# Four of five transposed tiles by transposing DMA, the other transfers on GpSimd's queue

### What does this kernel compute?

```python
def rmsnorm(x, g):
    xf = x.astype(jnp.float32)
    y = xf * lax.rsqrt(jnp.mean(xf * xf, axis=-1, keepdims=True) + EPS)
    return (y * g.astype(jnp.float32)).astype(x.dtype)
...
def gla_chunked(q, k, v, log_a, s0, chunk):
    ...
    def step(state, inp):
        qi, ki, vi, ai = inp
        cum = jnp.cumsum(ai, axis=2)
        diff = cum[:, :, :, None, :] - cum[:, :, None, :, :]
        decay = jnp.exp(jnp.where(causal[:, :, None], diff, -jnp.inf))
        scores = jnp.einsum('bhtd,bhsd,bhtsd->bhts', qi, ki, decay)
        o_intra = jnp.einsum('bhts,bhsv->bhtv', scores, vi)
        o_inter = jnp.einsum('bhtd,bhdv->bhtv', qi * jnp.exp(cum), state)
        last = cum[:, :, -1:, :]
        k_dec = ki * jnp.exp(last - cum)
        new_state = jnp.exp(last[:, :, 0, :])[..., None] * state + jnp.einsum('bhsd,bhsv->bhdv', k_dec, vi)
        return new_state, o_intra + o_inter
...
def gla_mixer(h, s0, w_in, w_a_up, b_a_up, g_onorm, w_out):
    bsz, t, _ = h.shape
    proj = h @ w_in
    q, k, v, gate, a_low = jnp.split(
        proj, [GLA_KW, 2 * GLA_KW, 2 * GLA_KW + GLA_VW, 2 * GLA_KW + 2 * GLA_VW], axis=-1)
    ...
    gate_logit = (a_low @ w_a_up + b_a_up).astype(jnp.float32)
    log_a = (jax.nn.log_sigmoid(gate_logit) / GLA_GATE_TAU).reshape(bsz, t, GLA_HEADS, GLA_DK)
    o, s_new = gla_chunked(q, k, v, log_a, s0, math.gcd(t, GLA_CHUNK))
    o = rmsnorm(o, g_onorm).astype(h.dtype)
    o = o.reshape(bsz, t, GLA_VW) * jax.nn.silu(gate)
    return o @ w_out, s_new

def cmlp_mixer(h, w_in, ln_g, ln_b, w_spatial, b_spatial, w_out):
    bsz, t, _ = h.shape
    u, v, gate = jnp.split(h @ w_in, 3, axis=-1)
    v = layernorm(v, ln_g, ln_b)
    ...
    mixed = jnp.einsum('gts,bnsgd->bntgd', ws, vg) + bs.T[:, :, None]
    z = u * mixed.reshape(bsz, t, CMLP_WIDTH) * jax.nn.silu(gate)
    return z @ w_out, v
# trunk: per layer h = rmsnorm(x), x = x + mixer(h); at the end rmsnorm(x)
```

### What was edited?

The h and qk tiles of layer one and the h and z tiles of layer two are no longer transposed by TensorE: SyncE issues for each one transposing DMA from the row-major tile in SBUF to the transposed tile in SBUF, and the PSUM banks and the copies of these tiles fall away. The og tile (and the decode rows' own) stays with TensorE. Every other transfer moves to GpSimd, in the old order up to weight piece 19 of layer two; pieces 20 to 23 now come behind the store of the final state and the broadcast rows, and each store of y stands in GpSimd's loop.

```diff
+        def gla_hT(t):
+            sp.wait_ge(h_act, 4 * t + 4)
+            if t >= 2:
+                sp.wait_ge(g_pe, 2 * (t - 1))
+            sp.dma_start_transpose(out=hTA[t % 2][:, :, :], in_=hA[:, :]).then_inc(hT_in[t % 2], 16)
+
+        def gla_qkT(t):
+            sp.wait_ge(qk_dve, 2 * t + 2)
+            if t >= 1:
+                sp.wait_ge(qkt_dve, 3 * (t - 1) + 2)
+            sp.dma_start_transpose(out=qkT[:, :, :], in_=qk[t % 2][:, :]).then_inc(qkT_in, 16)
+
+        gla_hT(0)
+        for s in range(NT + 1):
+            if s > 0:
+                gla_qkT(s - 1)
+            if s + 1 < NT:
+                gla_hT(s + 1)
+
+        def mlp_hT(t):
+            sp.wait_ge(h2_act, 2 * t + 2)
+            if t == 2:
+                sp.wait_ge(gg_pe, 2)
+                sp.wait_ge(u0_pe, 2)
+            if t > 2:
+                sp.wait_ge(u_pe, 2 * (t - 2))
+            sp.dma_start_transpose(out=hTB[t % 2][:, :, :], in_=hB[:, :]).then_inc(hT2_in[t % 2], 16)
+
+        def mlp_zT(t):
+            sp.wait_ge(zb_dve, 4 * t + 4)
+            if t > 0:
+                sp.wait_ge(y_pe, 2 * t)
+            sp.dma_start_transpose(out=zT[:, :, :], in_=zb[:, :]).then_inc(zT_in, 16)
+
+        mlp_hT(0)
+        for s in range(NT + 2):
+            if 0 <= s - 2 < NT:
+                mlp_zT(s - 2)
+            if s + 1 < NT:
+                mlp_hT(s + 1)
...
-        def gla_hT(t):
-            fresh(pe, "hT", t)
-            pe.wait_ge(h_act, 4 * t + 4)
-            if t == 0:
-                pe.wait_ge(init_dve, 1)
-            transposes8(banks_bf[bk("hT", t)], hA).then_inc(hT_pe, 1)
-
         def gla_qk(t, j):
             ps = fresh(pe, "qk", (t, j))
             weights_A(t, 4 * j + 4)
-            pe.wait_ge(hT_dve, t + 1)
+            pe.wait_ge(hT_in[t % 2], 16 * (t // 2 + 1))
             project(ps, hTA[t % 2], w_in_A, j * 512).then_inc(qk_pe, 1)
...
-        def mlp_zT(t):
-            fresh(pe, "zT", t)
-            pe.wait_ge(zb_dve, 4 * t + 4)
-            transposes8(banks_bf[bk("zT", t)], zb).then_inc(zT_pe, 1)
...
-            pe.wait_ge(zT_act, t + 1)
+            pe.wait_ge(zT_in, 16 * (t + 1))
             project(ps, zT, w_out, j * 512).then_inc(y_pe, 1)
...
             act.wait_ge(x_in[t], 16)
             if t > 0:
-                act.wait_ge(hT_pe, t)
+                act.wait_ge(hT_in[(t - 1) % 2], 16 * ((t - 1) // 2 + 1))
...
-        def mlp_zT(t):
-            act.wait_ge(zT_pe, t + 1)
-            if t > 0:
-                act.wait_ge(y_pe, 2 * t)
-            act.activation(out=flat(zT), in_=banks_bf[bk("zT", t)][:, 0:1024], func=AF.Copy).then_inc(zT_act, 1)
...
-        def gla_hT(t):
-            dve.wait_ge(hT_pe, t + 1)
-            if t >= 2:
-                dve.wait_ge(g_pe, 2 * (t - 1))
-            dve.tensor_copy(out=flat(hTA[t % 2]), in_=banks_bf[bk("hT", t)][:, 0:1024]).then_inc(hT_dve, 1)
...
-            pv = banks_bf[bk("qkT", t)]
-            dve.wait_ge(qkT_pe, t + 1)
+            pv = flat(qkT)
+            dve.wait_ge(qkT_in, 16 * (t + 1))
...
+        def load_wA(n):
+            if n >= 4:
+                pool.wait_ge(castA_dve if n % 2 == 0 else castA_act, (n - 4) // 2 + 1)
+            pool.dma_start(out=wA_stage(n), in_=wA_src(n)).then_inc(wA_in[n % 4], 16)
+
+        def load_wB(m):
+            if m >= NWB:
+                pool.wait_ge(castB_act if m % 2 == 0 else castB_dve, (m - NWB) // 2 + 1)
+            pool.dma_start(out=wB_stage(m), in_=wB_src(m)).then_inc(wB_in[m % NWB], 16)
...
+        for t in range(ALIAS0, NT):
+            load_x(t)
+        for m in range(20):
+            load_wB(m)
+        pool.wait_ge(S_dve, 5 * (NT - 2) + 4)
+        pool.dma_start(out=stp_d.rearrange("h d v -> d h v"), in_=Sst[:, :, :]).then_inc(stp_out, 16)
+        pool.wait_ge(stp_out, 16)
+        pool.wait_ge(x1_dve, 2 * (NT - 1))
+        pool.dma_start(out=lng_bc[:, :], in_=clng_d.partition_broadcast(128)).then_inc(lng_in, 16)
+        pool.dma_start(out=lnb_bc[:, :], in_=clnb_d.partition_broadcast(128)).then_inc(lnb_in, 16)
+        pool.dma_start(out=gfin_bc[:, :], in_=nf_d.partition_broadcast(128)).then_inc(fin_in, 16)
...
+        def mlp_store(t):
+            pool.wait_ge(yo_dve, 2 * t + 2)
+            pool.dma_start(out=y_d[t * 128:(t + 1) * 128, :], in_=yo[:, :]).then_inc(y_out, 16)
+
         mlp_rs(0)
+        for m in range(20, 32):
+            load_wB(m)
         for s in range(NT + 2):
             if s + 1 < NT:
                 mlp_rs(s + 1)
             if s < NT:
                 mlp_lnr(s)
+            if s == 1:
+                pool.wait_ge(vn_dve, 4)
+                pool.dma_start(out=vs_d, in_=vt[0][:, :]).then_inc(vs_out, 16)
             if 0 <= s - 2 < NT:
                 mlp_fin(s - 2)
+                mlp_store(s - 2)
```

More of the change, by code:

```diff
@@ L58, in bank_plan @@
 def bank_plan(NT):
-    uses = [("setup", i) for i in range(14)] + [("hT", 0)]
+    uses = [("setup", i) for i in range(14)]
     held = {}
@@ L75, in bank_plan @@
             parts[0] += [("cum", t1), ("U", t1)]
-            parts[1] += [("qkT", t1)]
             parts[2] += [("sc", t1)]
@@ L82, in bank_plan @@
             parts[1] += [("alow", s)]
-            if s + 1 < NT:
-                parts[2] += [("hT", s + 1)]
             parts[3] += [("gu", s)]
@@ L92, in bank_plan @@
                 uses += [("Ss", ((s - 2) * 7 + r, 0)), ("Ss", ((s - 2) * 7 + r, 1))]
-    uses += [("hT2", 0)]
     for s in range(NT + 2):
-        if 0 <= s - 2 < NT:
-            uses += [("zT", s - 2)]
         if 0 <= s - 1 < NT:
@@ L109, in bank_plan @@
         if s < NT:
-            if s + 1 < NT:
-                uses += [("hT2", s + 1)]
             uses += [("gg", (s, 0)), ("gg", (s, 1))]
@@ L213, in build @@
     qk = [A.alloc([D], BF16) for _ in range(2)]
+    qkT = A.alloc([8, 128], BF16)
     vbf = [A.alloc([D], BF16) for _ in range(2)]
@@ L277, in build @@
     h_act = sem("h_act")
-    hT_pe, hT_dve = sem("hT_pe"), sem("hT_dve")
+    hT_in = [sem("hT_in0"), sem("hT_in1")]
     qk_pe, qk_dve = sem("qk_pe"), sem("qk_dve")
@@ L284, in build @@
     cum_pe, dec_act = sem("cum_pe"), sem("dec_act")
-    qkT_pe, qkt_dve = sem("qkT_pe"), sem("qkt_dve")
+    qkT_in, qkt_dve = sem("qkT_in"), sem("qkt_dve")
     sc_pe, sc_dve = sem("sc_pe"), sem("sc_dve")
@@ L294, in build @@
     h2_act, rs_pool = sem("h2_act"), sem("rs_pool")
-    hT2_pe, hT2_dve = sem("hT2_pe"), sem("hT2_dve")
+    hT2_in = [sem("hT2_in0"), sem("hT2_in1")]
     vv_pe, vt_act, bn_dve, lnr_pool, nmr_dve, vhat_act, vn_dve = [sem(n) for n in (
@@ L299, in build @@
     gg_pe, sg1_act, u0_pe, u0_dve, u_pe, u_dve = [sem(n) for n in ("gg_pe", "sg1_act", "u0_pe", "u0_dve", "u_pe", "u_dve")]
-    mix_pe, zb_dve, zT_pe, zT_act = sem("mix_pe"), sem("zb_dve"), sem("zT_pe"), sem("zT_act")
+    mix_pe, zb_dve, zT_in = sem("mix_pe"), sem("zb_dve"), sem("zT_in")
     y_pe, x2_dve, sq_act, yo_sum = sem("y_pe"), sem("x2_dve"), sem("sq_act"), sem("yo_sum")
@@ L317, in emptied @@
             "setup": lambda: (setup_dve, t + 1),
-            "hT": lambda: (hT_dve, t + 1),
             "qk": lambda: (qk_dve, 2 * t + j + 1),
@@ L325, in emptied @@
             "U": lambda: (dec_act, 3 * t + 3),
-            "qkT": lambda: (qkt_dve, 3 * t + 2),
             "sc": lambda: (sc_dve, t + 1),
@@ L335, in emptied @@
             "outs": lambda: (x1s_dve, t + 1),
-            "hT2": lambda: (hT2_dve, t + 1),
             "u0": lambda: (u0_dve, t + 1),
@@ L341, in emptied @@
             "mix": lambda: (zb_dve, 4 * t + 2 * j + 2),
-            "zT": lambda: (zT_act, t + 1),
             "y": lambda: (x2_dve, 2 * t + j + 1),
@@ L557, in gla_cum @@
             pe.matmul(ps[:, 0:512], lhsT=UN, rhs=sp_lo[:, :], start=False, stop=True).then_inc(cum_pe, 1)
[L559 to L562, removed]
         def gla_scores(t):
@@ L668, in _ @@
         setup()
-        gla_hT(0)
         for s in range(NT + 2):
@@ L687, in _ @@
                 gla_ogT(t2)
-            if any1:
-                gla_qkT(t1)
             if any0:
@@ L696, in _ @@
                 gla_scores(t1)
-            if s + 1 < NT:
-                gla_hT(s + 1)
             round_end(s, 2)
@@ L713, in _ @@
                 round_end(s, 6)
[L715 to L718, removed]
         def mlp_u0(j):
@@ L722, in mlp_u0 @@
             weights_B(0, 4 * j + 4)
-            pe.wait_ge(hT2_dve, 1)
+            pe.wait_ge(hT2_in[0], 16)
             project(ps, hTB[0], w_in_B, j * 512).then_inc(u0_pe, 1)
@@ L728, in mlp_v @@
             weights_B(t, 12 + 4 * j)
-            pe.wait_ge(hT2_dve, t + 1)
+            pe.wait_ge(hT2_in[t % 2], 16 * (t // 2 + 1))
             project(ps, hTB[t % 2], w_in_B, D + j * 512).then_inc(vv_pe, 1)
@@ L760, in mlp_y @@
             weights_B(t, 32)
-            pe.wait_ge(zT_act, t + 1)
+            pe.wait_ge(zT_in, 16 * (t + 1))
             project(ps, zT, w_out, j * 512).then_inc(y_pe, 1)
-        mlp_hT(0)
         for s in range(NT + 2):
@@ L767, in _ @@
```

(59 more changed lines are left out.)

### What does the profiler show before the change?

The page is one execution under the profiler, slowest core; times in us unless marked ns, Lnnn a source line. Parts: engine busy times, 40 slices in busy tenths (PEclk is TensorE's granted clock), DMA queues, the critical chain, the costliest instruction groups (busy, mean ns, idle before and its releaser), DMA issues.

```text
span 823.0 us, 12446 instructions; the slowest of 8 cores (814.8 to 823.0 us)
## 1 busy us (share of the span) xinstructions
PE 652.5 (79%) x3658; PEld 321.5 (39%) x3658; DVE 476.3 (58%) x872; ACT 384.0 (47%) x735; POOL 38.3 (5%) x111
## 2 busy tenths in 40 slices
PE   0646676857999999999998643379999999999984
PEld 0212232423555545455554321134444444444431
DVE  2343865726666666666667641256666766676664
ACT  2255445123555555555555541445445544454431
POOL 0000000000000000000000000001111111111110
PEclk9956696977999999999999867579999999999997
DMA  8679445565800000000002558400000100010001
GB/s 257 177 231 299 152 124 164 174 204 158 277 1 2 1 1 1 2 1 2 1 1 78 179 183 261 143 27 26 27 27 26 52 26 27 26 53 26 27 27 76
DMA packets 42291, 73.00 MB, mean 89 GB/s; under 512 B 3276, under 2 KB 20706, under 8 KB 42227
## 3 DMA queue, kind: packets, MB, share of 16 engines
q1 hardware_dynamic: 42227, 72.21, 27.2%
HBM read 53.86 MB, written 18.35 MB: 88 GB/s over the span
## 4 chain that ended last, share of the span: by engine, by line
PE 25%; DVE 22%; DMA 20%; issue 14%; ACT 12%; POOL 3%; SPq 2%; DVEq 1%; ACTq 1%; POOLq 0%
PE ps L494 20%; DMA sts<-main 8%; DMA main<-gla_w_in 5%; DVE main L1340 3%; DMA main<-cmlp_w_out 3%; DVE main L1357 2%; ACT main L874 2%; DVE main L1325 2%; DVE main L1363 2%; DVE main L1320 2%; DVE main L1178 2%; ACT L849 2%; PE ps L488 2%; DMA main<-gla_w_out 2%; DVE main L1374 2%
## 5 line engine op out<-in xcount | busy, mean ns | idle before, releaser
L494 PE MATMUL ps<-main 128*128 128x512 bf16 x2176 | 520.5, 396 | 28.6 <-DVE main L1035 11.8
L494 PEld LDWEIGHTS ps<-main 128*128 128x128 bf16 x2176 | 213.3, 101 | 305.3 <-issue 90.5
L488 PE MATMUL ps<-main 128*128 128x128 bf16 x680 | 53.1, 228 | 63.8 <-ACT main L957 29.3
L488 PEld LDWEIGHTS ps<-main 128*128 128x128 bf16 x680 | 44.6, 102 | 80.4 <-issue 72.9
L997 ACT ACTIVATE main<-main 128x512 f32<-128x512 f32 x34 | 21.4, 629 | 78.9 <-DVE main L1363 74.2
L1166 DVE SCALAR_TENSOR_TENSOR main<-main,ps 128x256 f32<-128x256 f32 x60 | 24.8, 476 | 49.8 <-PE ps L590 49.8
L849 ACT ACT_TABLE_LOAD x17 | 21.8, 1283 | 56.3 <-PE ps L494 56.3
L973 ACT ACTIVATE main<-main 128x512 f32<-128x512 f32 x34 | 25.8, 806 | 45.0 <-DVE main L1333 45.0
L1325 DVE BATCH_NORM_STATS2 main<-main 128x6 f32<-128x512 f32 x34 | 23.5, 690 | 30.6 <-ACT main L966 30.6
L802 ACT ACTIVATE main<-main 128x512 bf16<-128x512 f32 x32 | 21.3, 714 | 42.5 <-DMA main<-gla_w_in 35.5
L1035 DVE TENSOR_TENSOR main<-main 128x1024 bf16<-128x1024 f32 x16 | 19.4, 1223 | 35.0 <-DMA main<-gla_w_in 23.4
(11 more groups left out here) (124 smaller groups left out, 790.9 us busy)
## 6 DMA issues: line engine op xcount, KB each, us to landing
main<-gla_w_in SPq DMA_DIRECT2D x24, 512.0 KB, 7.2
main<-cmlp_w_in SPq DMA_DIRECT2D x24, 512.0 KB, 4.8
main<-x SPq DMA_DIRECT2D x17, 512.0 KB, 8.4
y<-main SPq DMA_DIRECT2D x17, 512.0 KB, 2.6
main<-st SPq DMA_DIRECT2D x16, 512.0 KB, 4.3
sts<-main SPq DMA_DIRECT2D x16, 512.0 KB, 5.1
main<-gla_w_out SPq DMA_DIRECT2D x8, 512.0 KB, 7.0
main<-cmlp_w_out SPq DMA_DIRECT2D x8, 512.0 KB, 7.1
```

The lines of the kernel that those rows point to most:

```text
L488: last = pe.transpose(out=ps_bf[:, kt * 128:(kt + 1) * 128], in_=src[:, kt * 128:(kt + 1) * 128], identity=ident_bf[:, :])
L494: last = pe.matmul(ps[:, 0:512], lhsT=hT[:, kt, :], rhs=w3[:, kt, c0:c0 + 512], start=(kt == 0), stop=(kt == 7))
```

### How long did it take before?

| | before |
|---|---|
| time, median of 3 runs | 824.86 us (824.48 to 827.8) |
| the profiled execution | 824.75 us, span 823.0 us on core 0 |
| spans of the 8 cores | 814.8 to 823.0 us |
| mean granted TensorE clock | 0.907 to 0.923 of full |
| PE / DVE / ACT / POOL busy on core 0 | 652.5 / 476.3 / 384.0 / 38.3 us |

### What was predicted before the run?

TensorE was taken to bound the steady stretches of both layers. From 824.86 us, 28 us of saved transposes and copies came off and 12 us of queue and layer-change cost went on: 809 us, range 785 to 862.

### What happened to the run time?

The edit cost 4.3% of the run time.

| | before | after |
|---|---|---|
| time, median of 4 runs each | 824.67 us (824.17 to 827.8) | 860.49 us (859.18 to 861.85) |
| ratio, 95% interval | | 1.0426 [1.0394, 1.0459] |
| spans of the 8 cores | 814.8 to 823.0 us | 845.1 to 859.9 us |
| mean granted TensorE clock | 0.907 to 0.923 | 0.880 to 0.889 |
| PE / DVE / ACT / POOL busy, slowest core | 652.5 / 476.3 / 384.0 / 38.3 us | 623.9 / 455.9 / 368.6 / 135.6 us |

A forecast was written before the change was run, and what follows sets the result against it.

The forecast's parts named there:

- 28 us of gain: Both layers: 25 us from transposes taken off TensorE, plus perhaps 3 us of waits for copies out of PSUM.
- 12 of cost: First layer's weight loads on GpSimd's queue, 8 us, plus the change of layers, 4 us net.
- TensorE sets the time in the steady stretches of both layers: Attention and token-mixing layers: TensorE busy 66.09 of 70 us and 122.66 of 130 us, so it bounds the time.
- the price of a set: Eight transposes on TensorE: 0.45 us in the chain of waits, counted 56 times for 25 us.
- The transfers land in time: Transposing transfers in both layers: landing in 4 to 8 us, hidden if within roughly half a stage.
- 8 us for the first weights: First layer's 32 weight loads over four buffers: one more microsecond per round on GpSimd's queue costs 8 us.
- 4 us net: Change of layers: four more weight loads behind the state store take about 10 us; its earlier start returns some 6.
- The way to the other side: Slow transposes: two per stage need some 17 us, some 30 stages lengthen by 1.5 us; about 870 us; slower 0.38.
- a stage of 15.3 us: Present stage length, 561.99 less 546.68, set against some 17 us for a stage's two slow transposes.

The follow-up runs named there:

- the shorter loop: Kernel before, with the add of the layer norm's bias left out for the 16 prompt chunks; 802.86 us, ratio 0.9748.

### Why was the prediction wrong?

The main cause of the result: moving every other transfer from SyncE to GpSimd's queue, with the order that came with it, costs 25 us by itself (848.46 against 823.01 us, with all transposes still on TensorE). A burst of loads that met one transposing transfer costs 8.5 us more, and the transposes that left TensorE bought almost nothing. Forecast were 28 us of gain and 12 of cost; the stretches of the trace show 4 of gain and 37 of cost.

- **"TensorE sets the time in the steady stretches of both layers", the first step, failed, and the gain of 28 us with it.** It was read from busy time, 122.66 of 130 us in the token-mixing layer. There the stage is bound by a loop of VectorE, ScalarE and GpSimd operations of 16.4 us with no TensorE work in it, before and after; 14 stages took 228.9 us before and 228.4 after. In the kernel before, two VectorE adds less per stage, and nothing else, made the kernel 20 us faster and the stage 15.1 us. One stage shows what the forecast had in mind: between chunks 1 and 2 of this layer TensorE alone stood on the chain before, and there the change took the stage from 15.1 to 14.3 us on all eight cores. The chain from which the price of a set was read lies in just this stage. The Trainium skill, "Perfetto Trace Analysis", section Identifying the Most-Contended Engine, calls matmul busy time a poor measure of how close TensorE is to its limit. The trace does not bear that out here: TensorE was 94% busy, and the stage that it alone sets takes 15.1 of 16.4 us, 92%. What misled was to take the busiest engine for the one that the stage waits for.
- **In the attention layer only one of the two sets was on the chain.** The 11 stages from chunk 5 to 16 fell from 219.1 to 216.3 us, most of them from 19.8 to 19.4 us; the last, at the change of layers, grew from 20.5 to 22.1. The 0.4 us are about one set of 0.45 us (the h set, which stood between the score and output products in the chain); the qk set ran while TensorE waited for the transposed og tile anyway. In all, 3.3 us came back in the steady stretches, against 28 forecast. The price of a set, 0.45 us, was right; the count of sets on the path was not.
- **The transfers land in time in the steady stretches, as forecast, but not everywhere.** 4 to 8 us were expected; the median is 3.3 us, and 3.1 to 5.1 us were seen in the steady attention stages. Beside the first weight loads five took 12 to 17 us; that stretch was no longer than with the queue alone moved (95.2 against 96.2 us). One landed in 18.58 us, together with eleven loads of x that filled the DMA engines, and stretched its stage from 19.4 to 28.1 us. With the loads paced it landed in 3.8 us and the kernel was 8.5 us faster. The prediction left out that a transfer with a deadline now shares the engines with transfers without one. The Trainium skill, "DMA: Bandwidth & Descriptors", section SWDGE vs HWDGE vs iDMA, says that inside each DMA engine the two kinds of queue take turns; no run here shows the order of the packets.
- **The queue was priced at 8 us for the first weights, and the states were forgotten.** The direction was right and the place wrong: the weight rounds cost 2 to 5 us (four kernels with this queue), but the state rounds, in twelve of which a store must land before the next load, cost 10 us in the kernel with the queue alone moved (95.3 to 105.5 us). With only the states back on SyncE that stretch was 95.7 us and the kernel 8.5 us faster. Each round carries 0.8 us more from landing to next start. The full change has 109.3 us in this stretch; the further 3 to 4 us come with the transposing transfers, 0.3 us in each round, and why stays open.
- **The change of layers** was forecast at 4 us net and cost 5.7, 5.6 with the queue alone moved. The trade was seen rightly: 12 weight loads now follow the store of the final state where eight did, that store is issued 6.6 us earlier with the queue alone moved, and the last load 5.1 us later. No run moves the queue and keeps the order, so what of this is the queue and what the order is not shown.
- **The end** was not in the sum: from the last y rows to the end 4.1 us became 7.8 or 8.0 in every kernel whose y stores GpSimd issues. From the last scaling to the landing of the last store it is 0.8 us more (3.5 against 2.7 us on core 0). The rest is GpSimd's closing drain instruction: after, it ran from 853.34 to 859.68 us, 3.0 us past the time (856.7) when SyncE had seen every store land; before, it took 0.65 us and was over before the last store. Each y store also holds the one buffer of the y rows: from the scaling of the last rows but one to the reuse of the buffer it was 2.8 us before and 3.6 with the queue alone moved.
- **The way to the other side** was named as slow transposes, at 870 us. The time came close to that number by another road, so this is luck: the transposes were fast, the rest of the traffic was not. It also counted with a stage of 15.3 us, read at the start of the second layer; the steady stages take 16.4 and 19.8 us.

What stays open: whether the transposes would pay with the other transfers left on SyncE, or beside the shorter loop. Neither was run.

### What carries over to other kernels?

Before counting an engine's work as saved, follow the chain of waits through one steady stage: work that is not on it is worth nothing, and 94% busy is not 100%. Before moving transfers to another issuing engine, count the rounds in which a transfer waits for an earlier one to land and be reused; each pays the longer hop, here 0.8 us, twelve times over. A transfer that a stage waits for should not meet a burst that nobody waits for: spread the burst.

### What did the runs show of the hardware?

- A transposing DMA of 128 x 1024 bf16 from SBUF to SBUF lands 3.1 to 5.1 us after issue in the steady stretches (median 3.3), and holds SyncE for 1.23 us. It moves in small packets: 71,808 for 68 transfers, all under 512 B. In a full stretch (DMA share 1.03) one took 18.6 us, and the next 19.9 us and SyncE for 12.04 us.
- GpSimd issues a plain 512 KB transfer in 0.53 to 0.75 us and starts about 0.5 us after the semaphore; SyncE issues the state loads in 0.37 us, after 0.06. The median landing of the weight loads was the same when only the queue moved (7.0 us against 7.2 us), so the price is the hop and not the bandwidth.
- GpSimd's closing drain took 6.33 us right behind its last store, and 0.65 us in the kernel in which it issued no transfer.
